# Three slots of rounded weights, each at its own offset from the activations (mod 512 bytes)

**Profile.** One profiled execution on the slowest core, in us unless ns is written; L12 is line 12 of the kernel. 1 busy time (PEld: TensorE's weight loads), 2 busy tenths in 40 slices (PEclk: granted clock), 3 DMA queues, 4 the chain that ended last, 5 costly groups with the idle time before them and its releaser, 6 DMA issues.

```text
span 1338.4 us, 17696 instructions
## 1 busy us (share of the span) xinstructions
PE 1297.8 (97%) x6599; PEld 1092.2 (82%) x6599; DVE 734.4 (55%) x998; ACT 554.5 (41%) x885; POOL 260.2 (19%) x205
## 2 busy tenths in 40 slices
PE   6979999999999999999999999999999999999997
PEld 5667788898888888888898888887988888887885
DVE  4777655538645445422288788686575544553223
ACT  4466666546322332222364555464453222322112
POOL 0532200025211111000051111321431111110002
PEclk8999999999999999999999999999999999999999
DMA  4412222122333333333222111311223333332331
GB/s 158 128 49 64 72 72 71 48 79 80 110 97 101 101 94 92 89 98 94 84 75 68 48 48 55 87 48 48 80 86 104 94 94 98 100 115 79 95 95 63
DMA packets 190503, 112.34 MB, mean 84 GB/s; under 512 B 13696, under 2 KB 184773, under 8 KB 190446
## 3 DMA queue, kind: packets, MB, share of 16 engines
q1 hardware_dynamic: 188636, 106.81, 27.5%
q0 software_dynamic: 640, 2.10, 0.6%
q10 hardware_dynamic: 1170, 2.66, 0.5%
HBM read 109.43 MB, written 4.74 MB: 85 GB/s over the span
## 4 chain that ended last, share of the span: by engine, by line
PE 85%; DVE 8%; ACT 3%; issue 2%; POOL 1%; DMA 0%; POOLq 0%; ACTq 0%; SPq 0%; DVEq 0%
PE banks L432 26%; PE banks L434 25%; PE banks L433 25%; PE banks L1711 3%; DVE w_lo L427 1%; PE banks L1741 1%; PE banks L1629 1%; PE banks L1458 1%; DVE logits L1420 1%; PE banks L481 1%; DVE tf L701 1%; ACT logits L1431 1%; DVE probsT_lo L1470 1%; POOL stick_lo L1728 0%; DVE u_lo L711 0%
## 5 line engine op out<-in xcount | busy, mean ns | idle before, releaser
L427 DVE TENSOR_TENSOR w_lo<-w_raw,w_hi 128x1024 fp32r<-128x1024 f32 (+3 forms) x200 | 288.2, 1444 | 270.7 <-ACT w_hi L420 270.4
L432 PE MATMUL banks<-u_hi,w_hi 128*128 128x512 f32 (+1 forms) x1112 | 425.5, 383 | 5.8 <-DVE w_lo L427 4.3
L434 PE MATMUL banks<-u_hi,w_lo 128*128 128x512 f32 (+1 forms) x1112 | 419.5, 377 | 0.0
L433 PE MATMUL banks<-u_lo,w_hi 128*128 128x512 f32 (+1 forms) x1112 | 419.2, 377 | 0.0
L420 ACT ACTIVATE w_hi<-w_raw 128x1024 fp32r<-128x1024 f32 (+3 forms) x200 | 206.1, 1031 | 282.6 <-PE banks L434 282.5
L432 PEld LDWEIGHTS banks<-u_hi,w_hi 128*128 128x128 f32 x1112 | 210.6, 189 | 45.8 <-issue 4.9
L434 PEld LDWEIGHTS banks<-u_hi,w_lo 128*128 128x128 f32 x1112 | 210.3, 189 | 38.9
L433 PEld LDWEIGHTS banks<-u_lo,w_hi 128*128 128x128 f32 x1112 | 210.5, 189 | 38.0 <-issue 1.0
L904 POOL TENSOR_TENSOR up<-up,gate 128x512 f32<-128x512 f32 x44 | 71.9, 1635 | 375.1 <-DVE up L930 358.3
L885 ACT ACTIVATE gate<-gate 128x512 f32<-128x512 f32 x44 | 27.8, 632 | 202.2 <-DVE gate L926 202.2
L1728 POOL TENSOR_TENSOR stick_lo<-softplus,stick_hi 128x1280 fp32r<-128x1280 f32 x14 | 44.1, 3162 | 157.0 <-DVE stick_hi L1724 157.0
(11 more groups left out here) (256 smaller groups left out, 1983.1 us busy)
## 6 DMA issues: line engine op xcount, KB each, us to landing
w_raw<-in_ffn_w_gate_up_dram SPq DMA_DIRECT2D x88, 512.0 KB, 3.7
w_raw<-in_ffn_w_down_dram SPq DMA_DIRECT2D x30, 512.0 KB, 3.6
w_raw<-in_sb_w_qkv_dram SPq DMA_DIRECT2D x24, 512.0 KB, 3.8
w_raw<-in_ab_w_in_dram SPq DMA_DIRECT2D x17, 512.0 KB, 3.7
w_raw<-in_ffn_w_down_dram SPq DMA_DIRECT2D x16, 448.0 KB, 3.6
w_raw<-in_ab_w_out_dram SPq DMA_DIRECT2D x8, 512.0 KB, 3.9
w_raw<-in_sb_w_out_dram SPq DMA_DIRECT2D x8, 512.0 KB, 4.7
bias_by_distance<-bias_rows ACTq DMA_DIRECT2D x1, 2560.0 KB
```

The lines of the kernel that those rows point to most:

```text
L427: dve.tensor_tensor(wl[:, c.slot, 0:w], raw[:, c.slot, 0:w], wh[:, c.slot, 0:w].bitcast(F32), ALU.subtract).then_inc(w_lo, 1)
L432: nc.tensor.matmul(o, lh, rh, start=start, stop=False, skip_group_check=True)
L433: nc.tensor.matmul(o, lh, rl, start=False, stop=False, skip_group_check=True)
L434: return nc.tensor.matmul(o, ll, rh, start=False, stop=stop, skip_group_check=True)
```

**Old kernel.**

| | before |
|---|---|
| median time, two runs | 1338.55 us |
| span of the profiled execution | 1338.4 us |
| PE (matmul) busy | 1297.8 us, 97% |
| PEld (weight load) busy | 1092.2 us, 82% |
| DVE / ACT / POOL busy | 55% / 41% / 19% |
| chain that ended last | PE 85%, DVE 8%, ACT 3%, issue 2%, POOL 1% |
| granted TensorE clock, in 40 slices | 8 in the first, 9 (90% or more) in all others |
| mean DMA rate | 84 GB/s |

**Task.**

```python
for layer in range(DEPTH):
    u = rmsnorm(h, mix_pre_g[layer])
    if layer % 2 == 0:
        proj = u @ ab_w_in[e]
        ...
        mixed = jnp.concatenate([mla_out, moba_out], axis=-1) @ ab_w_out[e]
    else:
        qkv = (u @ sb_w_qkv[o]).reshape(B, S, 3, SB_HEADS, HEAD_DIM).transpose(2, 0, 3, 1, 4)
        mixed = stick_breaking_attention(qkv[0], qkv[1], qkv[2]) @ sb_w_out[o]
    h = h + rmsnorm(mixed, mix_post_g[layer])
    u = rmsnorm(h, ffn_pre_g[layer])
    gu = u @ ffn_w_gate_up[layer]
    f = (jax.nn.silu(gu[..., :D_FF]) * gu[..., D_FF:]) @ ffn_w_down[layer]
    h = h + rmsnorm(f, ffn_post_g[layer])
```

**Change tried.** The bottom of SBUF gets 96 bytes of padding, the shared region shrinks, and `w_hi` and `w_lo` become three tensors each with gaps between them. `u` and `w_raw` stay at 128 mod 512. `hidden`, `oA` and `so` start at 96, `oB` at 224. The slots of `w_hi` and `w_lo` start at 160, 192 and 384 (mod 512): 32, 64 and 256 past `u`, and 64, 96 and 288 past `hidden`, `oA` and `so`.

```diff
+        sb(ctx, "align_low", [P, 24])
         with ExitStack() as at0:
             vh = sb(at0, "v_hi", [P, 2, TT, 192], F32R)
...
-        sb(ctx, "stage_buffers", [P, 27680])
+        sb(ctx, "stage_buffers", [P, 27656 - 128])
         hT = sb(ctx, "residual", [P, KD, T])
...
         raw = sb(ctx, "w_raw", [P, NSLOT, 1024])
-        wh = sb(ctx, "w_hi", [P, NSLOT, 1024], F32R)
-        wl = sb(ctx, "w_lo", [P, NSLOT, 1024], F32R)
+        wh, wl = [], []
+        for n, gap in enumerate((8, 8, 48)):
+            sb(ctx, f"gap_{n}", [P, gap])
+            wh.append(sb(ctx, f"w_hi{n}", [P, 1024], F32R))
+        for n, gap in enumerate((72, 8, 48)):
+            sb(ctx, f"gap_lo{n}", [P, gap])
+            wl.append(sb(ctx, f"w_lo{n}", [P, 1024], F32R))
...
-            act.activation(wh[:, c.slot, 0:w], raw[:, c.slot, 0:w], ACT.Copy).then_inc(w_hi, 1)
+            act.activation(wh[c.slot][:, 0:w], raw[:, c.slot, 0:w], ACT.Copy).then_inc(w_hi, 1)
...
-                last = mm3(o, wh[:, c.slot, s], wl[:, c.slot, s], xh[:, first + k, :], xl[:, first + k, :],
+                last = mm3(o, wh[c.slot][:, s], wl[c.slot][:, s], xh[:, first + k, :], xl[:, first + k, :],
...
```

More of the change, by code:

```diff
@@ L426, in split_lo @@
             w = width(c.c0)
-            dve.tensor_tensor(wl[:, c.slot, 0:w], raw[:, c.slot, 0:w], wh[:, c.slot, 0:w].bitcast(F32),
+            dve.tensor_tensor(wl[c.slot][:, 0:w], raw[:, c.slot, 0:w], wh[c.slot][:, 0:w].bitcast(F32),
                               ALU.subtract).then_inc(w_lo, 1)
@@ L571, in f_pe @@
                     xh, xl = operands(pe, at)
-                    last = mm3(bank(b), wh[:, c.slot, s], wl[:, c.slot, s], xh, xl,
+                    last = mm3(bank(b), wh[c.slot][:, s], wl[c.slot][:, s], xh, xl,
                                start=(at == 0), stop=(at == total - 1))
@@ L630, in out_part @@
                 s = slice(k * P, (k + 1) * P)
-                last = mm3(bank(OUT_BANKS[ch][n]), wh[:, c.slot, s], wl[:, c.slot, s], *o_at(k),
+                last = mm3(bank(OUT_BANKS[ch][n]), wh[c.slot][:, s], wl[c.slot][:, s], *o_at(k),
                            start=(k == 0), stop=(k == KD - 1))
@@ L640, in half_products @@
                 xh, xl = o_at(at + k)
-                mm = mm3(bank(b)[:, half(h)], wh[:, c.slot, s], wl[:, c.slot, s], xh[:, half(h)], xl[:, half(h)],
+                mm = mm3(bank(b)[:, half(h)], wh[c.slot][:, s], wl[c.slot][:, s], xh[:, half(h)], xl[:, half(h)],
                          start=(at + k == 0), stop=(at + k == total - 1))
@@ L784, in tile @@
                 s = slice(kk * P, (kk + 1) * P)
-                return mm3(bank(bs[n])[:, half(h)], wh[:, cs3[n].slot, s], wl[:, cs3[n].slot, s],
+                return mm3(bank(bs[n])[:, half(h)], wh[cs3[n].slot][:, s], wl[cs3[n].slot][:, s],
                            uh[:, kk, half(h)], ul[:, kk, half(h)],
@@ L824, in two_products @@
                 for cc, b in ((c, b0), (c.later(1), b1)):
-                    mm = mm3(bank(b), wh[:, cc.slot, s], wl[:, cc.slot, s], uh[:, k, :], ul[:, k, :],
+                    mm = mm3(bank(b), wh[cc.slot][:, s], wl[cc.slot][:, s], uh[:, k, :], ul[:, k, :],
                              start=(k == 0), stop=(k == KD - 1))
@@ L1066, in products @@
                 tok, cols = slice(t * P, (t + 1) * P), slice(half * T, (half + 1) * T)
-                return mm3(bank(b), hidh[:, k, tok], hidl[:, k, tok], wh[:, c.slot, cols], wl[:, c.slot, cols],
+                return mm3(bank(b), hidh[:, k, tok], hidl[:, k, tok], wh[c.slot][:, cols], wl[c.slot][:, cols],
                            start=(k == 0), stop=(k == KF - 1))
```

**Outcome.** Slower: a run takes 0.87% more time than it did.

| | before | after |
|---|---|---|
| median | 1338.55 us | 1351.27 us |
| ratio, 95% interval | | 1.0087 [1.0068, 1.0107] |
| span of the profiled execution | 1338.4 us | 1347.9 us |

The forecast was 1332 us, range 1308 to 1357: the time lies in the range, but on the other side of 1338.55.

What follows compares the result with a forecast made beforehand. TensorE, busy for 97% of the span, was taken as the bound. From 1338.55 us, some 1,300 down, last and output products saving 5.5 ns each, 7 us, gave 1332 us, range 1308 to 1357.

Steps and rivals of the forecast that it cites:

- the offset sets the pitch: All matmuls: the distance of weights and moving tile mod 512 seems worth some 5 ns a matmul, at one granted clock.
- likeliest case: A small gain: down, last and output products come to 227 ns, saving 7 us; 1332 us.
- the first set: Some 2,112 gate/up matmuls and about 1,000 of the projections, at offset 0 before, given 32, 64 or 256 bytes.
- the second set: Some 1,300 down, last and output products, at 128 bytes before, given 64, 96 or 288; 1,300 x 5.5 ns saved, 7 us.
- the other side that was named: Offset 0 already best, others cost as 128 does; gate/up and projections pay 3,100 x 5.5 ns, 17 us: 1356 us.
- the 13 ns: Part of each matmul that is no columns; small offsets might remove it, 27 us in gate/up and projections.

**Why the prediction was wrong.**

**What set the time.** TensorE bounds the kernel, and the distance of its two operands mod 512 sets the time from one matmul to the next. Before, all gate/up matmuls had weights and activations at distance 0 and stood 226.7 ns apart. The change put two slots of three at 32 and 64 bytes, and there the matmuls stand 233 ns apart; in the third, at 256 bytes, 228 ns. That is the main cause of the 0.9%: with the three slots put back at distance 0, and everything else of the change kept, the pitch was 226.7 ns and the kernel took 1340.38 us beside 1339.12 us for the kernel before. The granted clock is not the cause: at 1.00 before and after, the gate/up stage of layer 1 grew by 4.6 us.

**Right: the offset sets the pitch, and what TensorE loses comes through to the time.** This was read from one loop of the kernel before, in which products from two buffers at different distances ran at 232.5 and 227.5 ns. With every buffer moved up by 32 bytes, so that only the distances stayed, the kernel took 1339.89 us: it is the distance that was read there, not the address. That the splits would cost nothing held too; they took 1443 ns and 1032 ns, as before.

**Wrong: which of the two sets would change.** The prediction's likeliest case put the loss of the first set, the matmuls with `u` that leave distance 0, at nothing, and let the second set gain: some 1,300 down, last and output products, slow at 128 bytes, would come to 227 ns at 64, 96 or 288 bytes and save 7 us. This is the step that failed. Down products stand at 233.0 to 234.1 ns at these distances and gained nothing, and the first set went from 226.7 to 233 ns in two slots of three. The prediction had rows for two distances alone, 0 and 128, and none for the new ones. The runs show that 32, 64, 96, 128 and 288 bytes all cost about 233 ns with a stationary weight tile, 0 is the best that ran, and 256 is nearly as good. So distance 0 is a special case here and not one good distance among several. That the time still lies in the range is owed to the other side that was named, and not to the likeliest case.

**The other side was named.** The sentence on how the time could rise said that 0 may already be the best and every other distance cost as 128 does, 3,100 matmuls x 5.5 ns, 17 us, 1356 us. This happened, in two slots of three: per gate/up stage, 41 full chunks x 24 matmuls x 4.8 ns (the mean of 6.3, 6.6 and 1.6 ns, what the three slots measured over those of before) is 4.7 us, and the two stages grew by 4.5 us (layer 0) and 4.6 us (layer 1) where the granted clock was 1.00 before and after. The sum of 17 us is too high because the slot at 256 bytes is nearly free and because half-width products, which the counts take in as half a full one each (1,968 + 288 / 2 are the 2,112 of gate/up), do not pay. The prediction's own rows had this: in the output projection before, 12 half-width products with `oA`, at 128 bytes, start at 284.93 us, the next 12 with `oB`, at 0, at the row below, and those after them at 287.81 us, 1.44 us for each dozen.

```profile
286.37 0.28 PE L432 MATMUL banks<-oB_hi,w_hi 128*128 128x256 f32 x1
```

From that projection on, half-width matmuls stand on average 118.7 to 120.1 ns apart before, by the tile that moves, and 117.4 to 118.5 ns after.

The attention stage of layer 1 holds projections with `u` too, which went from 229.9 to 232.7 ns on average: 504 matmuls of full width by 2.8 ns are 1.4 us. The stage as a whole lasted 218.6 us before and 218.5 us after, but in the execution before it holds 3.41 us at a granted clock of 0.50, the lower of the two levels, and after it holds none; behind that stretch, at a clock of 1.00 in both, it grew from 210.31 to 211.82 us. So the loss came through there as well. In the gate/up stage of layer 0 it is the other way round: after, such a stretch lies there, and of the 6.0 us by which the stage grew only 4.5 us are the distance's.

Together these three stages lost 10.6 us to the distance. What is left of the 12.7 us between the medians is not seen apart: the two executions after took 1349.6 and 1352.94 us, and only the first was profiled. The projections with `u` in layer 0, 432 matmuls by 3.7 ns in the traces, would give an estimated 1.6 us, yet the first gate/up stage began at 302.77 us against 303.31 us; the granted clock in the first 100 us was higher in the execution after. Windows of 10 to 20 us and 60 to 100 us, before and then after (the column before the DMA share is the granted clock):

```profile
10.00:20.00 10.00, 6.19 (x25) 5.12 (x24) 8.36 (x13) 4.89 (x7) 0.00 (x0) 0.75 0.66 196
...
60.00:100.00 40.00, 31.20 (x138) 24.19 (x137) 30.90 (x68) 24.00 (x52) 18.95 (x14) 0.91 0.27 78
```

```profile
10.00:20.00 10.00, 6.19 (x28) 4.88 (x26) 9.39 (x15) 5.38 (x8) 0.00 (x0) 0.83 0.67 197
...
60.00:100.00 40.00, 30.83 (x147) 24.41 (x148) 31.66 (x67) 23.89 (x52) 17.73 (x13) 0.96 0.26 74
```

**Also wrong: that a distance might take away the 13 ns.** The prediction saw 13 ns in each matmul that are no columns, and allowed for a distance that removes them, 43 us in all. No placement that ran went below 226.7 ns. The Trainium skill, in "TensorE: Matmul & The Clock Gate", section "Back-to-back issue gap", gives N / 2.4 + 2.5 ns for one matmul by itself, 216 ns for 512 columns; no stream of this kernel came to it, the nearest stood at 226.7 ns.

**The gain that was there.** It lay in the other move: bring `hidden`, `oA` and `so` to the weights' address instead of the weights away from `u`. That took the down products from 233.4 to 226.7 ns and the kernel to 1333.9 us, 0.9959 [0.9945, 0.9973] of the kernel before.

**What stays open** is what in the chip makes the distance count. A price for each weight load is out: `w_lo` alone 32 bytes off cost 20 ns in three matmuls, as much as all weights off. That a load only has to match the tile moving beside it is out as well: with both remainders 32 bytes up, each load matched that tile, and the matmuls stood 232.1 ns apart. A price for each matmul whose own two operands differ does not fit either: `w_lo` alone puts one matmul of three off and cost 20 ns in three, `w_hi` alone and the two remainders put two of three off and cost 14 to 17 ns. That all four tiles must agree, at 0 or nearly so at 256 bytes, would fit these runs; nothing that ran tests it further. Nor is it shown why full-width matmuls pay and half-width ones do not.

**What to carry to other kernels.**

When a stream of matmuls is the bound, read the time between starts stage by stage and compare it across operands: a few nanoseconds that differ at one clock and one shape can point to where the buffers lie. Put all parts of the stationary and of the moving operand at the same address mod 512 first (226.7 ns for 512 columns here), and move the slower pair to the faster one's distance rather than the faster to an untried one. Two measured distances say nothing on a third. Before the growth of a stage is put down to a change, look whether a stretch at the lower clock moved from one stage to another: 3.41 us at half the clock cost 1.5 us here, a third of what the change cost in a whole stage.

**What was not expected of the hardware.**

A 32-byte distance in one of the four tiles (`w_lo`) slowed three matmuls from 680 to 700 ns, the same as when all weights were off. With the roles exchanged (activations stationary, weights moving) the distance costs differently: at 64 bytes 229.3 ns, where the same pair with weights stationary stood at 233.4 ns. Matmuls of 256 columns showed no such cost between the kernel before (118.7 to 120.1 ns) and the changed one (117.4 to 118.5 ns).

The Trainium skill says in "TensorE: Matmul & The Clock Gate", section "Step-by-step: what each phase is for", that loading the next tile's weights takes no SBUF read bandwidth from the running matmul. No run here tests that, and the traces do not show what the distance acts on; they do show that where the two operands lie changes the pitch, 226.7 to 234.1 ns, with loads and matmuls in the same order.
